# Attention weight products of a fused encoder layer: four banks instead of two, and copies placed elsewhere in the programs of the copying engines

## The edit

Four banks, and the copies at other places.

`wk` pieces go to banks 2, 3, 4, 5 in turn, and `vw` pieces to banks 4, 5, 2, 3 in turn. A piece waits for the copy of the piece four before it, where it waited for the one two before. Because the second product now also uses the score banks, its third piece waits for the softmax exponentials of the first score tile (`m_p` at 1), its start waits for all `wk` copies, and the scores of the second tile wait for all `vw` copies. ScalarE copies `wk` at step 2, after the norm of output tile 2 and before the pre-norm of tile 1; it did so at step 3, after that pre-norm. VectorE does its `wk` copies before the scaled pre-norm of tile 1, where it did them after it. The number of products and of copies is the same.

```diff
--- before.py
+++ after.py
@@ -678,6 +678,9 @@
         def on(g, off):
             return 0 <= g - off < 16
 
+        def wbank(n):
+            return 4 + n % 2 if n % 4 < 2 else 2 + n % 2
+
         def pair_o(p):
 
             return PS if p == 1 else PX if p and p % 2 == 0 else PO
@@ -776,6 +779,9 @@
                         pe.wait_ge(m_kd, 8)
                     else:
                         pe.wait_ge(m_p, t)
+                    if t == 1:
+                        pe.wait_ge(m_wa, 8)
+                        pe.wait_ge(m_wd, 8)
                     for c in range(8):
                         for hf in range(2):
                             ins = pe.matmul(out=bank(2 * PS + hf), lhsT=mixT[:, c, XS[t]], rhs=wk[:, c, CS[hf]], start=c == 0, stop=c == 7)
@@ -804,23 +810,27 @@
             pe.wait_ge(d_wcq, 16)
             pe.wait_ge(m_s1, 2)
             for n in range(16):
-                if n >= 2:
-                    pe.wait_ge(m_kd if n % 2 else m_ka, n // 2)
+                if n >= 4:
+                    pe.wait_ge(m_kd if n % 2 else m_ka, n // 2 - 1)
                 for i in range(2):
                     h = 2 * (n % 2) + i
                     for dc in range(2):
-                        ins = pe.matmul(out=bank(2 + n % 2)[:, 256 * i:256 * i + 256], lhsT=wcqT[:, 2 * h + dc, TS[n // 2]], rhs=kcT[:, 2 * h + dc, :], start=dc == 0, stop=dc == 1)
+                        ins = pe.matmul(out=bank(2 + n % 4)[:, 256 * i:256 * i + 256], lhsT=wcqT[:, 2 * h + dc, TS[n // 2]], rhs=kcT[:, 2 * h + dc, :], start=dc == 0, stop=dc == 1)
                 ins.then_inc(m_k, 1)
 
         def pe_vw(pe):
 
             pe.wait_ge(d_wco, 32)
+            pe.wait_ge(m_ka, 8)
+            pe.wait_ge(m_kd, 8)
             for n in range(16):
                 mt, h, hf = (n // 2) % 2, n // 4, n % 2
-                if n >= 2:
-                    pe.wait_ge(m_wd if n % 2 else m_wa, n // 2)
+                if n == 2:
+                    pe.wait_ge(m_p, 1)
+                elif n >= 4:
+                    pe.wait_ge(m_wd if n % 2 else m_wa, n // 2 - 1)
                 for dc in range(2):
-                    ins = pe.matmul(out=bank(4 + hf), lhsT=vcT[:, 2 * h + dc, TS[mt]], rhs=wco[:, 2 * h + dc, CS[hf]], start=dc == 0, stop=dc == 1)
+                    ins = pe.matmul(out=bank(wbank(n)), lhsT=vcT[:, 2 * h + dc, TS[mt]], rhs=wco[:, 2 * h + dc, CS[hf]], start=dc == 0, stop=dc == 1)
                 ins.then_inc(m_w, 1)
 
         def pe_fill(pe, h):
@@ -1170,20 +1180,20 @@
                     t = g - C_AT
                     act.wait_ge(m_c, t + 1)
                     act_rms(act, pbig[PC][:], 16 + 2 * (t % 4), m_a2, t)
-                if g == 3:
-                    for n in range(0, 16, 2):
-                        act.wait_ge(m_k, n + 1)
-                        act.mul(out=wk[:, n // 2, 0:512], in_=bank(2), mul=1.0 / 16).then_inc(m_ka, 1)
                 if on(g, O_AT):
                     t = g
                     act.wait_ge(m_o, t + 1)
                     act_rms(act, pbig[pair_o(t)][:], 2 * (t % 4), m_a1, t)
+                if g == 2:
+                    for n in range(0, 16, 2):
+                        act.wait_ge(m_k, n + 1)
+                        act.mul(out=wk[:, n // 2, 0:512], in_=bank(2 + n % 4), mul=1.0 / 16).then_inc(m_ka, 1)
                 if on(g, T3_AT - 1):
                     act_n2(act, g - T3_AT + 1)
                 if g == 5:
                     for n in range(0, 16, 2):
                         act.wait_ge(m_w, n + 1)
-                        act.copy(out=vw[:, n // 2, 0:512], in_=bank(4)).then_inc(m_wa, 1)
+                        act.copy(out=vw[:, n // 2, 0:512], in_=bank(wbank(n))).then_inc(m_wa, 1)
                 if on(g, 1):
                     t = g - 1
                     act.wait_ge(m_x1, t + 1)
@@ -1450,17 +1460,17 @@
                 if g == 5:
                     for n in range(1, 16, 2):
                         dve.wait_ge(m_w, n + 1)
-                        dve.tensor_copy(out=vw[:, n // 2, 512:1024], in_=bank(5)).then_inc(m_wd, 1)
+                        dve.tensor_copy(out=vw[:, n // 2, 512:1024], in_=bank(wbank(n))).then_inc(m_wd, 1)
+                if g == 3:
+                    for n in range(1, 16, 2):
+                        dve.wait_ge(m_k, n + 1)
+                        dve.tensor_scalar(out=wk[:, n // 2, 512:1024], in0=bank(2 + n % 4), scalar1=1.0 / 16, scalar2=None, op0=ALU.mult).then_inc(m_kd, 1)
                 if on(g, 2):
                     t = g - 2
                     dve.wait_ge(m_n1, 3 * t + 3)
                     if t >= 2:
                         dve.wait_ge(m_t2[t % 2], 16 * (t // 2))
                     scaled(hb1[t % 2], x1[t], 8 + 2 * (t % 4), gcpre).then_inc(m_h1, 1)
-                if g == 3:
-                    for n in range(1, 16, 2):
-                        dve.wait_ge(m_k, n + 1)
-                        dve.tensor_scalar(out=wk[:, n // 2, 512:1024], in0=bank(3), scalar1=1.0 / 16, scalar2=None, op0=ALU.mult).then_inc(m_kd, 1)
                 if on(g, O_AT):
                     t = g
                     dve.wait_ge(m_a1, 3 * t + 3)
```

## The computation

```python
def _memory_cross_attention(h, mem_n, w_q, w_kv, w_o):
    q = (h @ w_q).reshape(b, s, CROSS_HEADS, CROSS_HEAD_DIM)
    kv = mem_n @ w_kv
    k, v = kv[..., :D_MODEL], kv[..., D_MODEL:]            # each reshaped to (b, m, heads, head_dim)
    p = softmax(einsum('bqhd,bkhd->bhqk', q, k) * CROSS_HEAD_DIM ** -0.5)
    o = einsum('bhqk,bkhd->bqhd', p, v).reshape(b, s, D_MODEL)
    return o @ w_o

mix = concatenate([attn_o, dn_o]) @ w_out
x = x + rms_norm(mix, g_mix_post)
x = x + rms_norm(_memory_cross_attention(rms_norm(x, g_cross_pre), rms_norm(mem, g_mem), w_cq, w_ckv, w_co), g_cross_post)
x = x + rms_norm(swiglu(rms_norm(x, g_ffn_pre), w_gate_up, w_down), g_ffn_post)
```

## Where the time went without the edit

| quantity | value |
|---|---|
| time, median of 3 runs | 1257.89 us (1257.81 to 1259.47) |
| profiled execution, its own time | 1256.71 us |
| its span, slowest core (core 7) | 1255.2 us |
| spans of the eight cores | 1245.5 to 1255.2 us |
| busy: TensorE, VectorE, ScalarE, GpSimd | 91%, 51%, 49%, 39% of the span |
| mean granted TensorE clock, core 7 | 0.975 |
| first `wk` product starts, last `vw` copy ends | 604.4 us, 647.5 us |

### Profiler output for the unedited kernel

One profiled execution on the slowest core, in us unless ns is written; L12 is line 12 of the kernel. 1 busy time (PEld: TensorE's weight loads), 2 busy tenths in 40 slices (PEclk: granted clock), 3 DMA queues, 4 the chain that ended last, 5 costly groups with the idle time before them and its releaser, 6 DMA issues.

```text
span 1255.2 us, 23954 instructions; the slowest of 8 cores (1245.5 to 1255.2 us)
## 1 busy us (share of the span) xinstructions
PE 1147.7 (91%) x7959; PEld 618.1 (49%) x7959; DVE 634.8 (51%) x1041; ACT 615.6 (49%) x1267; POOL 485.9 (39%) x416
## 2 busy tenths in 40 slices
PE   2688899999799998886789999999999999999997
PEld 1344445454477776764334444434444444444443
DVE  4676565567488888883557997522121111212111
ACT  3465436666389998884557777741111111111111
POOL 0332325442488889995324554221101220000022
PEclk9899999999799999997899999999999999999999
DMA  7987162431200000007945967777742124442011
GB/s 175 171 153 137 22 116 49 83 69 50 51 3 3 2 3 2 3 2 135 231 78 116 172 111 103 118 133 119 120 84 63 51 67 80 72 84 52 17 51 68
DMA packets 103570, 101.00 MB, mean 80 GB/s; under 512 B 72312, under 2 KB 83844, under 8 KB 103452
## 3 DMA queue, kind: packets, MB, share of 16 engines
q0 software_dynamic: 22896, 45.13, 22.9%
q1 hardware_dynamic: 80556, 54.34, 18.5%
HBM read 112.91 MB, written 8.59 MB: 97 GB/s over the span
## 4 chain that ended last, share of the span: by engine, by line
PE 72%; DMA 7%; POOL 6%; ACT 5%; issue 5%; DVE 4%; SPq 0%; ACTq 0%; DVEq 0%; POOLq 0%
PE pb L732 21%; PE pb L750 11%; PE pb L891 7%; DMA arena<-arena 6%; PE pb L765 4%; PE pb L781 4%; PE pb L799 3%; PE pb L840 3%; PE pb L1054 2%; PE pb L952 2%; PE pb L967 2%; POOL arena L1669 2%; PE pb L1058 2%; DMA arena<-x 1%; POOL arena L1681 1%
## 5 line engine op out<-in xcount | busy, mean ns | idle before, releaser
L732 PE MATMUL pb<-arena 128*128 128x512 bf16 x1216 | 262.8, 379 | 2.4 <-DVE arena L1415 2.4
L732 PEld LDWEIGHTS pb<-arena 128*128 128x128 bf16 x1216 | 118.9, 98 | 146.2 <-issue 2.9
L1415 DVE TENSOR_TENSOR arena<-pb,arena 128x512 bf16<-128x512 f32 x88 | 57.2, 687 | 219.5 <-ACT arena L1157 219.3
L1157 ACT ACTIVATE arena<-pb 128x512 bf16<-128x512 f32 x88 | 48.3, 594 | 218.1 <-PE pb L732 216.7
L750 PE MATMUL pb<-arena 128*128 128x512 bf16 x660 | 142.8, 379 | 0.0
L1272 ACT CAST arena<-pb 128x512 bf16<-128x512 f32 x224 | 124.6, 603 | 17.5 <-PE pb L1058 13.1
L1655 POOL DMA_DIRECT2D arena<-w_gu x40 | 21.5, 537 | 255.3 <-PE pb L732 196.6
L1054 PE MATMUL pb<-arena 128*128 128x128 bf16 x896 | 87.9, 221 | 22.6 <-DVE arena L1521 17.7
L750 PEld LDWEIGHTS pb<-arena 128*128 128x128 bf16 x660 | 64.6, 98 | 77.9
L687 POOL TENSOR_TENSOR arena<-arena 128x1024 f32<-128x1024 f32 (+1 forms) x16 | 36.4, 2275 | 150.7 <-DVE arena L654 144.2
L1521 DVE TENSOR_TENSOR arena<-pb,arena 128x256 bf16<-128x256 f32 x192 | 78.7, 420 | 26.0 <-PE pb L1054 23.8
(11 more groups left out here) (224 smaller groups left out, 2265.4 us busy)
## 6 DMA issues: line engine op xcount, KB each, us to landing
arena<-w_gu POOLq DMA_DIRECT2D x44, 512.0 KB, 6.2
arena<-x SPq DMA_DIRECT2D x32, 512.0 KB, 6.2
out<-arena SPq DMA_DIRECT2D x15, 512.0 KB, 2.6
arena<-arena SPq DMA_DIRECT2D x24, 256.4 KB, 3.8
arena<-w_dn POOLq DMA_DIRECT2D x11, 512.0 KB, 8.4
arena<-w_inr POOLq DMA_DIRECT2D x4, 1024.0 KB, 14.4
arena<-w_ckv POOLq DMA_DIRECT2D x4, 1024.0 KB, 11.4
arena<-w_cqt POOLq DMA_DIRECT2D x1, 2048.0 KB, 30.3
```

Source lines behind the costliest of these rows:

```text
L732: ins = pe.matmul(out=bank(B + 2 * a_ + nn), lhsT=w_[:, c, a_, :], rhs=h3T[:, c, CS[tg * 2 + nn]], start=c == 0, stop=c == 7)
L1415: dve.tensor_tensor(out=aT[(h // 2) % NFF][:, CS[h % 2]], in0=src, in1=sg[h % 2], op=ALU.mult).then_inc(f_at, 1)
```

## Expected

TensorE's waits before the dense part were taken as the bound: 1.4 us from the first product and 5.5 us from the second give 6.9 us, less 1.5 us for the clock: 5.4 us, near 1252.5 us, range 1248.0 to 1256.5 us.

## Timing with the edit

About level: a run takes 0.22% less time than it did.

The changed kernel took 1253.17 us (median of 20 runs) against 1255.04 us for the kernel before (20 runs, the three of the table above among them). The ratio is 0.9978, with a 95% interval of 0.9968 to 0.9988: 2.8 us shorter, between 1.5 and 4.0 us.

What follows compares the result with a forecast made beforehand.

Steps and rivals of the forecast that it cites:

- Only what moves the start of the dense part counts, and the rest follows: From the second tile's scores at 646.57 us TensorE runs dense; the change is worth what it moves that start.
- The first product, `wk`, ends 6.7 us earlier: First product: with four banks its copies end near 616.4 us and not at 623.08 us, 6.7 us earlier.
- Only 1.4 us of that survive: First scores: their transpose, issued at 608.1 us, lands near 624.2 us; they started at 625.57 us, so 1.4 us remain.
- The clock falls in the new wait and takes 1.5 us: First scores and output tile 5: TensorE's clock falls after idling, costing about 2 us, of which 1.5 us was taken off.
- The second product, `vw`, gains 5.5 us: Second product to the second tile's scores: about 8.6 us with four banks where it took 14.1 us, 5.5 us less.
- The terms add up: Start of the dense part: both products together gain 6.9 us, less 1.5 us for the clock, 5.4 us in sum.
- transposes that land late: Before the dense part: late transposes or a long clock fall leave 1257.5 us; within 0.2% had chance 0.12, slower 0.04.
- an early landing: First scores: if the transpose lands early instead, the gain nears 11 us; no separate chance given.

## Looking back

### Why the prediction was right in direction and its gain twice too large

The main cause of the outcome: the 2.8 us that the changed kernel is faster (ratio 0.9978, interval 0.9968 to 0.9988) come from the second product, `vw`, on four banks. With `vw` alone on four banks the kernel was 4.3 us faster than before (0.9966, interval 0.9952 to 0.9980); with `wk` alone on four banks and its copies moved, it was 2.3 us slower (1.0018, interval 1.0001 to 1.0034). The two sum to -2.0 us, with which the measured -2.8 us agrees. The `wk` product gives nothing because the first scores behind it wait for a DMA transpose that lands too late, and TensorE's clock falls in that wait.

The forecast was 5.4 us faster, at 1252.5 us. The direction was right and the time was inside the range, but the measured gain was half of the sum. That the times still lie close (1253.17 us measured) is in part luck: the kernel before came out at 1255.04 us over 20 runs, 2.85 us below the three runs the forecast started from.

In what follows, "dense" is the stretch from the second tile's scores on, in which TensorE has hardly a gap, and lengths of stages and landings are, where nothing else is said, means of the eight cores in one profiled execution of each kernel.

Point by point:

- *Only what moves the start of the dense part counts, and the rest follows.* Right on the mean: from the second tile's scores to the end it took 609.7 us before and 609.9 us after. Core by core it is one of two lengths, 608.6 to 609.0 us or 610.1 to 610.4 us, by whether the clock falls once more at the start of the feed-forward part; three cores had the short one before and two after.
- *The first product, `wk`, ends 6.7 us earlier.* Nearly: its products took 12.2 us and not 17.7, 5.5 us less.
- *Only 1.4 us of that survive, because the first scores wait for a transpose that lands 16 us behind its issue.* Right in mechanism and nearly in size. On all eight cores of the changed kernel the first scores start 4.1 to 4.2 us plus the landing time behind the first `wk` product (landings of 14.3 to 18.3 us); the mean start came 1.0 us earlier. The margin of 1.4 us was read off core 7; three other cores of the kernel before had none and already waited for the transpose, up to 2.38 us. Part of the 1.0 us may be chance, as the mean landing was 17.1 us in the execution before and 16.4 us in the changed one. When 1 MB of gain loads was moved behind the transpose, the landing came 1.8 us earlier and the scores 1.9 us.
- *The clock falls in the new wait and takes 1.5 us.* Right: 1.55 us on the mean (6.9 to 8.45 us for the first scores and the next output tile), on seven of eight cores. Filling part of the wait with 16 matmuls kept the full clock on five of eight. On core 6 the granted clock was 0.75 over the wait and 0.66 over the scores; the weight loads of the scores start 0.43 us apart, and the output tile that follows, at a clock of 1.00, takes 0.22 us per matmul. The Trainium skill, TensorE: Matmul & The Clock Gate, section "The HAM clock gate", describes two levels, 1.2 and 2.4 GHz, the upper one for a busy engine. The trace agrees by these spacings, which differ by a factor of two.
- *The second product, `vw`, gains 5.5 us.* This is the term that was mis-sized most. It gained 4.4 us (13.3 to 8.9). The length after was estimated well (8.6 us); the length before was read off core 7 alone, the slowest, which took 14.1 us, while the mean of the cores is 13.3 us and the best 12.7 us.
- *The terms add up.* With measured sizes they give 1.0 - 1.55 + 4.4 = 3.9 us, against 5.4 us forecast; 1.1 us of the difference is the second product. The kernel's time moved by 2.8 us (1.5 to 4.0), an interval that holds the 3.9 us, so the runs ask for no further term. A term that was left out is possible: the change spreads the cores apart. From the first `wk` product to dense the eight cores took 40.7 to 43.2 us before and 34.2 to 40.6 us after, as a slow first product had mostly hidden how late the transpose lands; by that alone the slowest core could gain less than the mean. For the full change the runs do not show this: the slowest core's span was 4.5 us over the mean of the eight before and 4.4 us after (27 and 16 runs). With `wk` alone on four banks there is a hint of it (mean core +0.7 us, slowest core +2.1 us, and in the profiled execution the three longest spans were those with the three latest transposes, 17.1, 18.0 and 19.7 us).

Why the first transpose takes 14 to 18 us where the one issued at 629.3 us on core 7 of the kernel before, as the queues emptied, took 4.7 us: it most likely shares the DMA engines with the loads issued ahead of it. The Trainium skill, DMA: Bandwidth & Descriptors, section "Queues, rings and completion order", says that an engine consumes descriptors of one ring in order and takes turns between rings packet by packet. The trace agrees in so far as the DMA share (1 stands for all 16 engines busy) is 0.87, 1.08, 1.19 and 0.95 in four stretches from 604 to 632 us on core 7 of the kernel before, and as moving two loads of its own queue behind it brought the landing forward by 1.8 us; how much comes from the other queue, with the loads of `w_co`, no run here shows.

The forecast named two ways out. In the first, transposes that land late, above all that of the second tile, bring the time back to that of before. They did not: the second tile's transpose was issued 11.6 to 11.9 us behind the first and not 5.0 to 7.0 us, but it landed 11 us or more before its scores started on every core. In the second, an early landing gives 11 us; the shortest landing of the first transpose was 14.3 us.

### What to carry to other kernels

Before speeding up a stage, write down what else its end waits for and when that arrives; here a 5.5 us faster product ran into a DMA that was already the limit on three cores and within 0.3 to 2.4 us of it on the others. The part of the change that had no such second wait behind it passed on what it gained: made alone, it took 4.2 us off its stage and 4.3 us off the time. Read a stage's length on all cores before putting it in a sum; here the slowest core of the profile was also the one where the stage was longest (14.1 us against a mean of 13.3 us). Ask as well whether a change exposes a delay that varies from core to core, for then the slowest core may gain less than the mean.

### What the runs showed of the hardware that was not expected

- The clock falls within a wait of a few microseconds, but not on every core alike. With 16 more matmuls put into the wait, two cores waited another 2.76 us and then took 5.30 us for the 16 matmuls of the scores, while with `wk` alone on four banks three cores waited 3.10 to 3.29 us and took 3.61 us, as at the full clock.
- The same wait can end either way in one execution, and it sets 1.7 us of a core's time. At the start of the feed-forward part TensorE waits 2.45 to 2.46 us for VectorE on every core. In the kernel before, the granted clock of the 4 us behind that wait was 1.00 on cores 2, 5 and 7 and 0.59 to 0.62 on the other five; the three took 608.6 to 609.0 us from the second tile's scores to the end, the five 610.1 to 610.4 us. In the changed kernel two cores kept the full clock, with `wk` alone on four banks none did. Core 7 and core 3 of the kernel before, the wait and the window behind it:

```profile
833.55 17.64 PE L732 MATMUL pb<-arena 128*128 128x512 bf16 x81 [2.45 <-DVE arena L1415]
833.55:837.55 4.00, 4.00 (x19) 1.85 (x20) 0.00 (x0) 0.00 (x0) 0.00 (x0) 1.00 1.19 194
```

```profile
828.92 22.37 PE L732 MATMUL pb<-arena 128*128 128x512 bf16 x96 [2.46 <-DVE arena L1415]
828.92:832.92 4.00, 4.00 (x12) 1.53 (x13) 0.00 (x0) 0.00 (x0) 0.00 (x0) 0.62 1.10 200
```

- The first transpose is issued 3.8 us behind the first `wk` product because the norm ahead of it took 3.29 us on VectorE, where others of its shape take 1.28 us. On core 6 of the changed kernel a GpSimd addition ran from 600.95 to 603.32 us, and the norm, begun at 601.12 us, ended 1.09 us behind it:

```profile
600.95 2.37 POOL L1634 TENSOR_TENSOR arena<-arena 128x1024 f32<-128x1024 f32 x1
601.12 3.29 DVE L1449 SCALAR_TENSOR_TENSOR arena<-arena 128x1024 bf16<-128x1024 f32 x1 [0.54 <-ACT arena L1175]
604.49 6.17 SPq L1761 DMA_TRANSPOSE arena<-arena  x1
614.77 1.29 DVE L1449 SCALAR_TENSOR_TENSOR arena<-arena 128x1024 bf16<-128x1024 f32 x1 [1.18 <-ACT arena L1175]
```

  The Trainium skill, SBUF — State Buffer, section "Who interferes with whom", says that a VectorE instruction with two SBUF inputs contends with a GpSimd instruction that reads SBUF, and calls it an exclusive lock on a shared port pair. These times agree with a norm that stood still until the addition was done. With the transpose now setting the first scores, those 2 us probably lie on the path; no run took them away.
